# A pooling branch as fp32 matmuls with constant matrices, in a two-block transformer kernel on one Trainium2 core

### What is the reference?

```python
POOL_WINDOWS = (2, 4, 8, 16)

def pool_branch(u, w_grp, scale, w_o):
    uf = u.astype(jnp.float32).reshape(B, S, POOL_GROUPS, POOL_GD)      # 4 groups of 256 features
    cz = jnp.pad(jnp.cumsum(uf, axis=1), ((0, 0), (1, 0), (0, 0), (0, 0)))
    t = jnp.arange(S)
    for g, w in enumerate(POOL_WINDOWS):
        c = cz[:, :, g]
        prev = jnp.pad(c, ((0, 0), (w - 1, 0), (0, 0)))[:, :S]
        cnt = jnp.minimum(t + 1, w).astype(jnp.float32)[None, :, None]
        outs.append((c[:, 1:] - prev) / cnt)
    pooled = (jnp.stack(outs, axis=2) - uf).astype(u.dtype)
    y = jnp.einsum('bsgc,gcd->bsgd', pooled, w_grp).reshape(B, S, POOL_D) * scale
    return y @ w_o
```

### Which lines change?

The pooling inputs are computed token-major, and the window means become matmuls over the tokens. The host makes a constant per group, the 256x256 matrix that takes the tokens to the mean of the window less the token itself; only its upper triangle by blocks is kept, 128x256 and 128x128. `windows` (768 KB) replaces `inv_count` and is loaded to `win` at the place of `cnt`.

The pool gemms become two of 512 columns in form T (`inputs(2)` for groups 2 and 3, `inputs(0)` for 0 and 1), with 2 row tiles per unit instead of 4, so that a unit stays 512 KB; `unit_of` gives the view of a buffer. They are evacuated by `vec_v2` with the norm's factor per token. A step `window` per group follows, placed after the next query gemm or pool gemm: TensorE makes four fp32 matmuls into the statistics bank, ScalarE rounds the result straight into `gh`, and VectorE forms `gl` from the bank. The step's place in the list is where all three do it. GpSimd's sums, the eight splits after query 3 and the zero columns of `pu` are gone. The number of units is as before, so the attention's and the convolution's steps keep their places among them.

```diff
     def gemm(w, col, kts, x, evac, ft0=0, form="F", cols=COLS, side=(), src=None, **k):
-        p = dict(k, id=len(pairs), x=x, last_unit=len(units) + -(-kts // UNIT_KT) - 1, cols=cols)
+        per = UNIT_KT * COLS // cols if cols > COLS else UNIT_KT
+        p = dict(k, id=len(pairs), x=x, last_unit=len(units) + -(-kts // per) - 1, cols=cols)
...
         def queries_pool():
-            for name, j in (("pool", 3), ("pool", 2), ("q", 1), ("pool", 1), ("pool", 0), ("q", 2), ("q", 3)):
-                if name == "q":
-                    z2(l, "q", j, "evac_scaled", dst="q", ft=2 * j, by=HD ** -0.5)
-                else:
-                    z2(l, "pool", j, "evac_pool", ft=2 * j)
-                    add("window", g=j, l=l)
-            for g in (3, 2, 1, 0):
-                for f in (2 * g, 2 * g + 1):
-                    add("split", buf="G", gen=key + "p", src="pooled", f=f, ft0=0, after=readers.get("G"), v=0)
+            after = readers.get("G")
+            def inputs(j):
+                z2(l, "pool", j, "evac_v2", form="T", cols=2 * COLS, dst="pt", c0=j * COLS)
+            def query(j):
+                z2(l, "q", j, "evac_scaled", dst="q", ft=2 * j, by=HD ** -0.5)
+            def window(g):
+                add("window", l=l, g=g, gen=key + "p", after=after, s=new_stat())
+            inputs(2)
+            query(1)
+            window(3)
+            inputs(0)
+            window(2)
+            query(2)
+            window(1)
+            query(3)
+            window(0)
...
-                  pu=[P, NF, POOL_PAD + T], tmp2=[P, NF, T], gt2=[P, 2, 2, T], bt2=[P, 2, T],
-                  cnt=[P, 4, T])
+                  pu=[P, NF, T], tmp2=[P, NF, T], gt2=[P, 2, 2, T], bt2=[P, 2, T],
+                  win=[P, 4, T + P])
...
+    def unit_of(buf, i, u):
+        if u["cols"] <= COLS:
+            return buf[:, i, 0:u["nkt"], 0:u["cols"]]
+        wide = buf[:, i].rearrange("p k n -> p (k n)").rearrange("p (k n) -> p k n", n=u["cols"])
+        return wide[:, 0:u["nkt"], :]
...
+        def pe_window(k):
+            ps, u, g = STAT.rearrange("p (a t) -> p a t", a=2), BUF["pt"], k["g"]
+            stat_free(k["s"])
+            pe.wait_ge(*done(("tm", "pt", k["l"], g * COLS)))
+            pe.wait_ge(sems["windows_in"], at("win", k["l"]))
+            for i in range(2):
+                f = 2 * g + i
+                pe.matmul(ps[:, i, 0:T], u[:, 0, f * P:(f + 1) * P], o_m["win"][:, g, 0:T], start=True, stop=False)
+                mm = pe.matmul(ps[:, i, P:T], u[:, 1, f * P:(f + 1) * P], o_m["win"][:, g, T:T + P], start=False, stop=True)
+            mm.then_inc(sems["pe_norm"], 1)
+            up("pe_norm", ("stat", k["s"]))
...
+        def act_window(k):
+            f = 2 * k["g"]
+            act.wait_ge(sems["pe_norm"], at("stat", k["s"]))
+            if k["after"] is not None:
+                act.wait_ge(sems["gemm_done"], at("unit", k["after"]))
+            act.copy(o_m["gh2"][:, f:f + 2, :], STAT.rearrange("p (a t) -> p a t", a=2)).then_inc(sems["act_split"], 1)
...
         def vec_v2(k):
             for t in range(TT):
-                dve.tensor_scalar(BUF[k["dst"]][:, t, k["c0"]:k["c0"] + COLS], slot(k["id"])[:, t, :], RT[:, t:t + 1], None, ALU.mult).then_inc(sems["vec_drain"], 1)
+                dve.tensor_scalar(BUF[k["dst"]][:, t, k["c0"]:k["c0"] + k["cols"]], GP[:, k["id"] % 2, t, 0:k["cols"]], RT[:, t:t + 1], None, ALU.mult).then_inc(sems["vec_drain"], 1)
...
         def vec_pads2(k):
             dve.memset(o_m["zp"][:, :, 0:CONV_K - 1], 0.0).then_inc(sems["vec_conv"], 1)
-            dve.wait_ge(sems["vec_conv"], up("vec_conv"))
-            dve.memset(o_m["pu"][:, :, 0:POOL_PAD], 0.0).then_inc(sems["vec_conv"], 1)
...
-        def vec_pool_in(k):
-            dve.wait_ge(sems["gemm_done"], at("unit", k["last_unit"]))
-            dve.tensor_tensor(o_m["pu"][:, k["ft"]:k["ft"] + 2, POOL_PAD:], slot(k["id"]), bc(RX[:]), ALU.mult).then_inc(sems["vec_conv"], 1)
+        def vec_window(k):
+            f = 2 * k["g"]
+            dve.wait_ge(sems["act_split"], at("split_hi", "G", k["gen"], f))
+            dve.tensor_tensor(o_m["gl2"][:, f:f + 2, :], STAT.rearrange("p (a t) -> p a t", a=2), o_m["gh2"][:, f:f + 2, :], ALU.subtract).then_inc(sems["vec_split"], 1)
...
-                pool.dma_start(o_m["cnt"][:], bass.AP(tensor=a["inv_count"].tensor, offset=0, ap=[[0, P], [1, 4 * T]])).then_inc(sems["count_in"], 16)
+                pool.dma_start(o_m["win"][:], a["windows"]).then_inc(sems["windows_in"], 16)
...
-        def pool_window(k):
...
+    windows = []
+    for w in (2, 4, 8, 16):
+        behind = t[None, :] - t[:, None]
+        share = (1.0 / np.minimum(t + 1, w)).astype(np.float32)
+        m = np.where((behind >= 0) & (behind < w), share[None, :], np.float32(0.0)) - np.eye(T, dtype=np.float32)
+        windows.append(np.concatenate([m[:P], m[P:, P:]], axis=1))
```

More of the change, by code:

```diff
@@ L37 @@
 FFN_K = 3
-POOL_PAD = 15
 LAYERS = 2
@@ L101, in gemm @@
     def gemm(w, col, kts, x, evac, ft0=0, form="F", cols=COLS, side=(), src=None, **k):
-        p = dict(k, id=len(pairs), x=x, last_unit=len(units) + -(-kts // UNIT_KT) - 1, cols=cols)
+        per = UNIT_KT * COLS // cols if cols > COLS else UNIT_KT
+        p = dict(k, id=len(pairs), x=x, last_unit=len(units) + -(-kts // per) - 1, cols=cols)
         pairs.append(p)
-        n = -(-kts // UNIT_KT)
+        n = -(-kts // per)
         for j in range(n):
-            nk = min(UNIT_KT, kts - j * UNIT_KT)
-            u = dict(k, n=len(units), w=w, col=col, kt0=j * UNIT_KT, nkt=nk, x=x, ft0=ft0, form=form, cols=cols,
+            nk = min(per, kts - j * per)
+            u = dict(k, n=len(units), w=w, col=col, kt0=j * per, nkt=nk, x=x, ft0=ft0, form=form, cols=cols,
                      pair=p["id"], first=j == 0, last=j == n - 1, src=src)
@@ L614, in build @@
     o_b1["bt1"] = o_b1["rg"][:, 0]
-    wide = POOL_PAD + T
-    WIN = [SQ[:].rearrange("p f t -> p (f t)")[:, i * 2 * wide:(i + 1) * 2 * wide].rearrange("p (a t) -> p a t", a=2)
-           for i in range(2)]
     RT8 = sb("adapt_gain", [P, NF])
-    MGS = {"b1": SQ[:], "m": o_m["pu"][:, :, POOL_PAD:]}
+    MGS = {"b1": SQ[:], "m": o_m["pu"][:]}
     last_x = max([k["v"] for kind, k in steps if kind == "residual"], default=0)
@@ L727, in ready_of @@
                 "MG": ("mg",) + (k.get("mg") or ()) + (f // 2,), "q": ("o", "diff" + gen[1], f),
-                "xq": ("o", "cross" + gen[1], f // 2), "pooled": ("pooled", gen[:2], f // 2),
+                "xq": ("o", "cross" + gen[1], f // 2),
                 "TMP": ("cln", gen[:2], f), "memf": ("memf", gen[:2], f // 4)}[src]
@@ L1613, in vec_v2 @@
             for t in range(TT):
-                dve.tensor_scalar(BUF[k["dst"]][:, t, k["c0"]:k["c0"] + COLS], slot(k["id"])[:, t, :], RT[:, t:t + 1], None, ALU.mult).then_inc(sems["vec_drain"], 1)
+                dve.tensor_scalar(BUF[k["dst"]][:, t, k["c0"]:k["c0"] + k["cols"]], GP[:, k["id"] % 2, t, 0:k["cols"]], RT[:, t:t + 1], None, ALU.mult).then_inc(sems["vec_drain"], 1)
                 up("vec_drain", ("evac", k["id"]))
             mark(("tm", k["dst"], k["l"]), "vec_drain")
-            mark(("tm", k["dst"], k["l"], k["c0"]), "vec_drain")
+            for c in range(k["c0"], k["c0"] + k["cols"], COLS):
+                mark(("tm", k["dst"], k["l"], c), "vec_drain")
         def vec_softmax(k):
@@ L2046, in shape_constants @@
     t = np.arange(T)
-    inv = np.stack([(1.0 / np.minimum(t + 1, w)).astype(np.float32) for w in (2, 4, 8, 16)])
+    windows = []
[4 more added lines that the diff above has]
+        windows.append(np.concatenate([m[:P], m[P:, P:]], axis=1))
+    windows = np.ascontiguousarray(np.stack(windows, axis=1).astype(np.float32))
     return {"ident": np.eye(P, dtype=np.float32), "flip": np.ascontiguousarray(np.eye(P, dtype=np.float32)[::-1]),
-            "headsum": heads, "onehot": np.ascontiguousarray(onehot), "inv_count": inv}
+            "headsum": heads, "onehot": np.ascontiguousarray(onehot), "windows": windows}
 def declare(nc, arrays):
```

53 lines of the change are left out of this document (17 added, 36 removed).

### What does the profiler show before the change?

The page is one execution under the profiler, slowest core; times in us unless marked ns, Lnnn a source line. Parts: engine busy times, 40 slices in busy tenths (PEclk is TensorE's granted clock), DMA queues, the critical chain, the costliest instruction groups (busy, mean ns, idle before and its releaser), DMA issues.

```text
span 2489.3 us, 43843 instructions
## 1 busy us (share of the span) xinstructions
PE 2331.3 (94%) x18041; PEld 2234.1 (90%) x18041; DVE 1713.9 (69%) x2665; ACT 1200.6 (48%) x1811; POOL 136.9 (6%) x114
## 2 busy tenths in 40 slices
PE   6998898999999998999999999999988999999997
PEld 5976898999999987889898999999987889898997
DVE  5666886886664896877555664664896887555663
ACT  2564545764444534555535444444433455535443
POOL 1000000110010012000000110110012000000110
PEclk7998999999999998999999999999998999999998
DMA  8534584657656552346444655656552346444652
GB/s 239 172 117 135 162 254 152 188 181 230 190 174 190 169 172 77 119 127 189 142 145 135 183 183 152 187 173 203 159 161 77 116 130 189 136 143 134 186 178 85
DMA packets 402039, 400.39 MB, mean 161 GB/s; under 512 B 18006, under 2 KB 399304, under 8 KB 401841
## 3 DMA queue, kind: packets, MB, share of 16 engines
q1 hardware_dynamic: 399457, 389.27, 51.6%
q0 software_dynamic: 2384, 8.32, 1.1%
HBM read 396.45 MB, written 1.09 MB: 160 GB/s over the span
## 4 chain that ended last, share of the span: by engine, by line
PE 73%; DVE 18%; ACT 5%; issue 4%; DMA 1%; DVEq 0%; ACTq 0%; POOL 0%; POOLq 0%
PE gemm_ps L847 60%; DVE weights_lo L1418 5%; DVE y L1867 4%; PE misc_ps L975 2%; PE misc_ps L974 2%; PE gemm_ps L850 2%; PE misc_ps L918 2%; PE misc_ps L927 1%; DVE mod_partial L1515 1%; ACT weights_hi L1101 1%; ACT e L1224 1%; DVE y L1566 1%; PE misc_ps L1007 1%; PE misc_ps L971 1%; PE misc_ps L992 1%
## 5 line engine op out<-in xcount | busy, mean ns | idle before, releaser
L1418 DVE TENSOR_TENSOR weights_lo<-raw_weights,weights_hi 128x1024 fp32r<-128x1024 f32 x704 | 836.8, 1199 | 469.3 <-ACT weights_hi L1101 467.3
L847 PE MATMUL gemm_ps<-h_hi,weights_hi 128*128 128x256 f32 x3664 | 1052.1, 287 | 44.6 <-DVE h_lo L1552 28.2
L1101 ACT CAST weights_hi<-raw_weights 128x1024 fp32r<-128x1024 f32 x704 | 718.7, 1033 | 681.8 <-PE gemm_ps L847 626.5
L847 PE MATMUL gemm_ps<-h_lo,weights_hi 128*128 128x256 f32 x3664 | 1036.9, 283 | 0.0
L847 PE MATMUL gemm_ps<-h_hi,weights_lo 128*128 128x256 f32 x3664 | 1035.1, 282 | 0.0
L847 PEld LDWEIGHTS gemm_ps<-h_hi,weights_hi 128*128 128x128 f32 x3664 | 702.5, 192 | 54.3 <-issue 49.4
L847 PEld LDWEIGHTS gemm_ps<-h_lo,weights_hi 128*128 128x128 f32 x3664 | 702.5, 192 | 3.8 <-issue 2.7
L847 PEld LDWEIGHTS gemm_ps<-h_hi,weights_lo 128*128 128x128 f32 x3664 | 700.3, 191 | 0.0
L847 PE MATMUL gemm_ps<-hidh,weights_hi 128*128 128x256 f32 x880 | 247.9, 282 | 1.5 <-DVE weights_lo L1418 1.5
L847 PE MATMUL gemm_ps<-hidl,weights_hi 128*128 128x256 f32 x880 | 245.9, 279 | 0.0
L847 PE MATMUL gemm_ps<-hidh,weights_lo 128*128 128x256 f32 x880 | 245.6, 279 | 0.0
(11 more groups left out here) (284 smaller groups left out, 2573.9 us busy)
## 6 DMA issues: line engine op xcount, KB each, us to landing
raw_weights<-in_ffn_w_dram SPq DMA_DIRECT2D x256, 512.0 KB, 3.9
raw_weights<-in_w_in_dram SPq DMA_DIRECT2D x200, 512.0 KB, 3.7
raw_weights<-in_w_mod_dram SPq DMA_DIRECT2D x48, 512.0 KB, 4.9
raw_weights<-in_w_up_dram SPq DMA_DIRECT2D x44, 512.0 KB, 4.6
raw_weights<-in_xattn_kv_dram SPq DMA_DIRECT2D x32, 512.0 KB, 4.2
raw_weights<-in_w_out_dram SPq DMA_DIRECT2D x24, 512.0 KB, 3.7
raw_weights<-in_w_down_dram SPq DMA_DIRECT2D x20, 512.0 KB, 4.7
raw_weights<-in_w_branch_dram SPq DMA_DIRECT2D x16, 512.0 KB, 4.6
```

The costliest lines, as they stand in the source:

```text
L847: mm = pe.matmul(ps[:, c, 0:T], w[:, m, kt, c * P:(c + 1) * P], x[:, f, :], start=start, stop=stop_)
L1101: act.copy(WH[s], RAWB[:, u["raw"] % RAW, 0:u["nkt"], 0:u["cols"]]).then_inc(sems["weights_rounded"], 1)
L1418: dve.tensor_tensor(WL[s], RAWB[:, u["raw"] % RAW, 0:u["nkt"], 0:u["cols"]], WH[s], ALU.subtract).then_inc(sems["weights_rest"], 1)
```

### What were the times without the change?

| | us |
|---|---|
| median of three timed runs | 2492.33 (2488.66 to 2495.91) |
| the profiled execution | 2491.14 |
| its span in the profile | 2489.3 |
| TensorE (PE) busy | 2331.3, 94% |
| TensorE weight loads (PEld) | 2234.1, 90% |
| VectorE (DVE) | 1713.9, 69% |
| ScalarE (ACT) | 1200.6, 48% |
| GpSimd (POOL) | 136.9, 6%, 114 instructions |
| mean granted TensorE clock | 0.961 |

### What did the forecast say?

TensorE was taken as the bound, with GpSimd mattering through what waits for it. Gains of 13 and 14.5 us in the two layers, less 5 for clock falls: 2491.1 - 22.5 = 2468.6, plus 1.2 to the median: 2470; range 2458 to 2486.

### What happened to the run time?

The kernel now needs 0.97% less time.

The changed kernel takes 2466.60 us (median of six timed runs, 2461.93 to 2469.55), against 2490.66 for the kernel before on the same chip; the ratio is 0.9903, interval 0.9893 to 0.9914. That is 24.1 us less; 2470 had been forecast, 22.3 less than the 2492.33 then known. The profiled execution took 2468.38 us and spans 2466.6, 22.7 less than before.

A forecast was written before the change was run, and what follows sets the result against it.

The forecast's parts named there:

- GpSimd holds the taps: In the query and pooling stretch, GpSimd's window sums slow six VectorE conv taps from 2.04 to 7.79 us, 5.75 us of delay.
- Rival 2: The six conv taps aren't slow because of GpSimd and stay at 1.3 us each; 2492, no change; chance 0.08.
- To `scores` 1: Start of TensorE's second scores step, layer 0: exponentials done 6.35 us earlier, start at 928.5 instead of 934.83, gap 0.4 left.
- To `scores` 2: Start of TensorE's third scores step, layer 0: at 946.0, 11.7 us earlier, without the low clock's 5.35 us loss.
- To `subln`: The norm's matmul on TensorE, layer 0: 26.8 us less 3.5 of low clock plus 2.6 for two windows, so at 971.9.
- 512 columns: Pool gemm matmuls of 512 columns cost 0.213 to 0.236 us each; a layer gains 0 to 2.2 us, taken as nothing.
- Rival 4: By the skill's 131 ns per 512-column matmul, 48 of 96 matmuls each 0.1 us shorter, 5 us a layer: 2460; chance 0.02.
- rival 3: VectorE reads windows late, so TensorE waits for the statistics bank, some 2.5 us at each hand-over; some 2504; chance 0.08.
- The wait for the query evacuation's slot: At the second `pool_w` gemm, TensorE waits 3 to 5 us for the PSUM slot that the last query's evacuation frees.
- To `scores` 5: End of the query and pooling stretch: 11.8 to 14.7 us earlier in layer 0, 13 taken; 14.5 in layer 1.
- The 5 us set against it for falls at the gaps that stay: TensorE clock falls at remaining gaps, counted as one or two of 4 us, 5 us in all, against the 27.5 gain.
- Rival 1: Clock falls stay, since gaps of 0.4 and 0.2 us before scores suffice; 8 us of gain left, 2484; chance 0.14.

### Why was the prediction right?

- *GpSimd holds the taps*: shown from both sides, by taking its work out and by putting it back, and with the kind of access that does it. Rival 2 falls.
- *To `scores` 1*: 10.1 us behind `scores` 0 was forecast (928.5 against 918.4), 10.25 measured, with the gap of 0.4 as 0.41. *To `scores` 2*: 27.6 forecast, 28.2 measured; the chain from the turn, 11.07 us, is 11.07 again. *To `subln`*: 53.5 and 54.5. *From there to the last query's evacuation*: 11.35 forecast, 11.36 measured (974.38 to 985.74).
- *Windows*: 0.65 us a pair forecast, 0.66 measured, and on the path up to `subln`, as doubling them showed. *The evacuation to `pu`*: 0.75 taken, 0.745 measured; the window split 0.68 and 0.684:

```profile
L1649 DVE TENSOR_SCALAR pu<-gemm_ps,rstd_tok 128x512 f32<-128x512 f32 x8 | 5.6, 745 | 0.0
...
L1908 DVE TENSOR_TENSOR gl<-misc_ps,gh 128x512 fp32r<-128x512 f32 x8 | 5.5, 684 | 0.2
```

- *512 columns*: 0.213 to 0.236 us, taken at the upper end; measured 0.23, so nothing is gained by them. Rival 4 falls: the Trainium skill, TensorE: Matmul & The Clock Gate, section Back-to-back issue gap, gives 131 ns, the trace 0.23 us, and the trace decides. *The bank* (rival 3): no wait for it is in TensorE's list; window 1 was read 1.6 us before `subln` came (972.7, 974.38).
- *The wait for the query evacuation's slot*: 3 to 5 us forecast, 4.33 measured.
- *To `scores` 5 — the step that failed*: 82.5 to 85.4 us were forecast and 84.2 taken; 87.5 measured, and 87.2 in layer 1. The mechanism was right: the clock did fall at that wait, in both layers. The size was not. I set one end at VectorE's time and the other at TensorE's with the low clock, and took a value between them. With the fall there is nothing between: `scores` 4 is late by it, the softmax behind it follows, and `scores` 5 waits 0.71 us more for that. From the evacuation to `scores` 5 it took 21.7 us where 20.6 was the upper end. Of the miss in layer 0, 1.2 us is the middle that was taken, 1.0 had come about by `subln`, and 1.1 is this last piece. In the two layers the term was 3.35 + 3.07 us too good.
- *The 5 us set against it for falls at the gaps that stay*: none came at the gaps of 0.41, 0.19 and 0.71 us of layer 0 or at those of layer 1, and layer 1 lost the one that it had behind `scores` 5 (85.8 us to the norm became 82.9). So the sum came out (22.5 forecast, 22.7 measured between the two profiles) because two terms of some 6 to 8 us were wrong in opposite directions; that the total came so close was luck, the path up to the second `pool_w` gemm was not. *Rival 1*, that the falls at the scores stay, did not happen; what happened is that one fall went from the scores to the `pool_w` gemm.
- *What the profile couldn't say*: that GpSimd's removal alone, 2469.6, gives about the whole gain, that the early splits by themselves add nothing to it (2476.3), and that the token-major inputs with their windows, added to those, bring it back (2466.6).

### What carries over to other kernels?

When GpSimd reads SBUF beside a chain of VectorE instructions that read two SBUF inputs, look at their durations first, not at GpSimd's small share of the span: the 49 us of work taken from it here, 2% of the span, were worth 1% of the time. When TensorE waits, price the clock behind the wait as a term of its own, by the granted clock of the stretch behind it: here the clock behind a 4.3 us wait cost 4.9 us more, shortening a wait without removing it gained 4 us in one kernel and nothing in another, and filling it with spare matmuls in both layers gained 7.5 to 11 us. Between a limit with the clock fall and one without it there is no middle to take: price both, and give each its chance.

### What was not expected of the hardware?

The length of a wait doesn't tell whether the clock falls behind it. In the kernel before without GpSimd's sums, the same two waits, 1.30 and 1.45 us, stand in both layers; here are the stretches behind them, layer 0 and then layer 1 (1.31 and 1.45):

```profile
929.68:940.00 10.32, 10.32 (x69) 8.76 (x70) 8.26 (x17) 4.25 (x6) 0.00 (x0) 1.00 0.34 104
947.66:958.00 10.34, 10.34 (x44) 7.88 (x45) 6.24 (x10) 0.31 (x1) 0.00 (x0) 0.67 0.28 78
1849.44:1860.00 10.56, 10.56 (x45) 7.84 (x46) 6.84 (x15) 1.85 (x3) 0.00 (x0) 0.68 0.32 99
1870.52:1881.00 10.48, 10.48 (x69) 8.90 (x70) 7.83 (x13) 1.73 (x3) 0.00 (x0) 1.00 0.27 77
```

In layer 0 the clock held behind the first wait and fell behind the second, in layer 1 the other way round. Elsewhere a wait of 0.68 us was followed by a fall (the splits moved ahead, no sums) and one of 2.91 by none in one layer and one in the other (windows twice). What decides it stays open; it makes differences of 3 to 5 us a layer between executions of kernels that differ little. And where VectorE and GpSimd collide, either can be the one that stands. In the run with the six instructions put back, GpSimd's first one started 0.17 us behind the start of VectorE's second weight rest in both layers. In layer 0 it was done in 1.99 us, and the first tap ended only after it; in layer 1 it took 4.37 us, while the six taps beside it ran at full speed. What decides that stays open too.
